# Attention bias as a factor behind exp, and one output-projection update in three moved to ACT and POOL

## Chip, cores and metric

One Trainium2 chip, all 8 cores. Each core runs the same program on one sample of the batch, with no exchange between cores. The metric is the device time of one execution, taken on the slowest core, in microseconds.

## What is computed

A two-layer backbone on 2048 latent tokens and 256 context tokens of width 1024. Each layer is a half SwiGLU, a token mixer, and a second half SwiGLU; each of the three is modulated per channel, gated, added to the residual `h` and closed by a LayerNorm. Both mixers are attention with 16 heads of 64 channels; all latent queries also read all context keys.

```
# mixer 0 (layer 0): 8 x 16 neighbourhood of a 32 x 64 grid, learned bias per head
s_win = q k^T * 64**-0.5 + bias          # bias is -1e30 outside the window
p = softmax(concat([s_win, s_ctx]));  y = (p v) @ w_o
# mixer 1 (layer 1): keys within +-128 tokens, rotary, one sink logit per head
s_win = where(|pos_q - pos_k| <= 128, q k^T * 64**-0.5, -1e30)
p = softmax(concat([s_win, s_ctx, sink]));  y = (p v) @ w_o
h = layer_norm(ALPHA * h + gate * y)
```

## The kernel before

**Layout.** The residual `hT` is kept in SBUF in f32, channels on partitions: 8 chunks `c` of 128 channels by five token tiles `t`, four of 512 latent tokens and one of 256 context tokens. `uT` is its modulated bf16 copy. Weights come through a ring of three slots of 8 KB per partition; `w_get` (L292) asks for the next group of weights and lets `w_issue_upto` (L282) write the DMAs of up to two groups more into POOL's queue (L288). A DMA into a slot waits for all readers of the slot's last content, and, since all DMAs of a group name the same slot, each waits for the landing of the one before it.

**Order.** Nothing is reordered by a planner. `Sched.op` (L84) appends an operation to its engine's list in program order and works out waits on other engines' counters from the `rd` and `wr` lists (L57). Every engine runs its own list in order.

**Mixer** (L833). Heads go in pairs, `pr` = 0 to 7, a pair filling 128 partitions. `qkv_pair` (L710) projects keys, values and queries; `KBD` and `VBD` hold the keys and values of both heads as a block diagonal, one block for 64 keys. `attention_pair` (L638) walks a flat list of items. An item is one block of 64 keys for a run of n queries of one tile: four context blocks without bias at n = 512, then the window blocks. In layer 0 a pair has 73 items, of which 53 have a bias: 11 of them at n = 512, and 6 each at 448, 384, 320, 256, 192, 128 and 64; in layer 1 it has 60 items, of which 44 have a mask: 16 at n = 320 with two masked edges of 63 columns, and 8, 8, 6, 6 at 256, 192, 128 and 64 with one edge.

For item x the order of issue is: exp on ACT from a PSUM bank into a bf16 buffer `PT` (L685), then on PE the scores of item x + `LA`, then on PE the two products of item x, the output with `VBD` (L693) and the row sums with a block of ones (L695). Four banks take scores (x mod 4), three `PT` buffers take probabilities (x mod 3), `LA` is 2. The bias is added on PE: after the score matmul (L666) a second one with the identity as weights adds the table of the ring slot (layer 0, n columns) or the mask `maskw` (layer 1, one or two of 63 columns) into the same bank (L669). At the end of each query tile ACT forms the reciprocal of the sums by Ln and Exp (L701, L704), and DVE writes the normalised output `OT` (L706).

**Output projection** (L864). After every second pair, 8 chunks times the tiles: two matmuls (L870, L872) into bank 4 or 5 in turn, and `z_update` (L520) on DVE, `h = bank * gate + h`, which frees the bank (L524). That is 40 updates in layer 0 and 32 in layer 1, three times a layer with this form (pairs 1, 3, 5); after pair 7 the projection runs in `tail_pipeline` with six banks and the LayerNorm behind it. `cnt["y"]` counts updates through the whole program. The FFN's projections use the same `z_update`. `mod_step` (L388) computes one piece of the modulation between the stages: a w_mod slot, 32 narrow matmuls (L401) and a DVE addition.

Of the kernel before, what the change touches and what calls it, by code (L numbers as in the profile page):

```python
# [6 lines left out]
F32 = mybir.dt.float32  # L7
BF16 = mybir.dt.bfloat16
AF = mybir.ActivationFunctionType
# [108 lines left out]
def build_program(stop=None):  # L118
# [28 lines left out]
    with es:  # L147
# [88 lines left out]
        def emit(sc, plan):  # L236
# [30 lines left out]
            R_rope = Res()  # L267
            R_rope2 = Res()
            R_mask = Res()

            def h_res(tiles, cs=range(KC)):
                return [R_h[c][t] for c in cs for t in tiles]
# [242 lines left out]
                                                       in_=hT[:, :, off:off + n]),  # L515
                           "outd", rd=[R_h[c][t] for c in range(KC)])

            cnt = {"sa": 0, "av": 0, "y": 0}

            def z_update(l, i, c, t, bank):  # L520
                off, n = TILES[t]
                s_ = 1 if t == 4 else 0
                hv = hT[:, c, off:off + n]
                sc.op("dve", lambda e: e.scalar_tensor_tensor(out=hv, in0=banks[bank][:, 0:n], scalar=Gcol[:, l, i, c, s_:s_ + 1],  # L524
                                                              in1=hv, op0=ALU.mult, op1=ALU.add),
                      rd=[R_bank[bank], R_cols[l][i], R_h[c][t]], wr=[R_h[c][t]])
# [111 lines left out]
            def attention_pair(l, pr, pl, si, qbanks):  # L638
                exp_scale = 1.0 if l == 0 else 0.125
                flat = []  # L640
                for qi, qb in enumerate(qbanks):
                    its = na_items(qb) if l == 0 else wa_items(qb)
                    for ii, it in enumerate(its):
                        flat.append((qi, qb, ii, len(its), it))
                nI = len(flat)
                sbank = [None] * nI

                def emit_qk(x):
                    qi, qb, ii, nits, (kt, q0, q1, bias) = flat[x]
                    bk = x % 4  # L650
                    sbank[x] = bk
                    qoff = TILES[qb][0]
                    n = q1 - q0

                    extra = []
                    if bias is not None:
                        if bias[0] == "tb":
                            extra.append((0, n, ring_view(si, 3072, [960])[:, bias[1]:bias[2]]))
                        else:
                            for (lo, hi) in ((0, 63), (257, 320)):  # L660
                                a_, b_ = max(bias[1], lo), min(bias[2], hi)
                                if a_ < b_:
                                    extra.append((a_ - bias[1], b_ - bias[1], maskw[:, a_:b_]))

                    def f(e):
                        last = e.matmul(banks[bk][:, 0:n], lhsT=KBD[:, kt, :], rhs=qT[:, qoff + q0:qoff + q1],  # L666
                                        start=True, stop=(len(extra) == 0))
                        for xi, (c0, c1, bap) in enumerate(extra):
                            last = e.matmul(banks[bk][:, c0:c1], lhsT=ident, rhs=bap, start=False,  # L669
                                            stop=(xi == len(extra) - 1))  # L670
                        return last
                    rd = [R_KBD[kt // 8], R_q[qb], R_cst]
                    if bias is not None:
                        rd.append(R_slot[si] if bias[0] == "tb" else R_mask)
                    sc.op("pe", f, rd=rd, wr=[R_bank[bk]])

                LA = 2
                for x in range(min(LA, nI)):
                    emit_qk(x)
                for x in range(nI):  # L680
                    qi, qb, ii, nits, (kt, q0, q1, bias) = flat[x]
                    n = q1 - q0
                    bk = sbank[x]
                    pb = x % 3
                    sc.op("act", lambda e, bk=bk, pb=pb, n=n: e.activation(out=PT[:, pb, 0:n], in_=banks[bk][:, 0:n],  # L685
                                                                           func=AF.Exp, scale=exp_scale),
                          rd=[R_bank[bk]], wr=[R_PT[pb]])
                    if x + LA < nI:
                        emit_qk(x + LA)
                    ob = 4 + 2 * (qi % 2)  # L690

                    def f(e, kt=kt, q0=q0, q1=q1, n=n, pb=pb, ob=ob, ii=ii, nits=nits):
                        e.matmul(banks[ob][:, q0:q1], lhsT=VBD[:, kt, :], rhs=PT[:, pb, 0:n],  # L693
                                 start=(ii == 0), stop=(ii == nits - 1))
                        return e.matmul(banks[ob + 1][:, q0:q1], lhsT=onesbd, rhs=PT[:, pb, 0:n],  # L695
                                        start=(ii == 0), stop=(ii == nits - 1))
                    sc.op("pe", f, rd=[R_VBD[kt // 4], R_PT[pb], R_cst], wr=[R_bank[ob], R_bank[ob + 1]])
                    if ii == nits - 1:
                        qoff, nq = TILES[qb]
                        escol = es_sb[:, pr:pr + 1] if l == 1 else zero_col[:, 0:1]  # L700
                        sc.op("act", lambda e, ob=ob, nq=nq, escol=escol: e.activation(  # L701
                            out=rsb[:, 0, 0:nq], in_=banks[ob + 1][:, 0:nq], func=AF.Ln, bias=escol),
                            rd=[R_bank[ob + 1], R_es], wr=[R_rsb[0]])
                        sc.op("act", lambda e, nq=nq: e.activation(out=rsb[:, 0, 0:nq], in_=rsb[:, 0, 0:nq], func=AF.Exp, scale=-1.0),  # L704
                              rd=[R_rsb[0]], wr=[R_rsb[0]])
                        sc.op("dve", lambda e, ob=ob, nq=nq, qoff=qoff: e.tensor_tensor(  # L706
                            out=OT[:, pl, qoff:qoff + nq], in0=banks[ob][:, 0:nq], in1=rsb[:, 0, 0:nq], op=ALU.mult),
                            rd=[R_bank[ob], R_rsb[0]], wr=[R_OT[pl][qb]])
# [124 lines left out]
            def mixer(l, ctx_out, nxt):  # L833
# [5 lines left out]
                if l == 1:  # L839
                    sc.dma("pool", lambda e: e.dma_start(out=ropeC[:], in_=rope_cs[:, 0, :]), "aux", wr=[R_rope])  # L840
                    sc.dma("pool", lambda e: e.dma_start(out=ropeS[:], in_=rope_cs[:, 1, :]), "aux", wr=[R_rope2])
                    sc.dma("pool", lambda e: e.dma_start(out=maskw[:], in_=wa_mask), "aux", wr=[R_mask])
                for pr in range(8):
                    if l == 0:
                        si = w_get(("qkv", l, pr), qkv_dmas(l, pr))
# [2 lines left out]
                    else:  # L848
# [4 lines left out]
                        si = w_get(("qkv", l, pr), qkv_dmas(l, pr))  # L853
                        qkv_pair(l, pr, si, qtiles, "q")
                    pl = pr % 2
                    attention_pair(l, pr, pl, si, qtiles)
                    mod_step()
                    if pl == 0:
# [5 lines left out]
                    def outproj(c, t, so=so, wo=wo, lastp=lastp):  # L864
# [7 lines left out]
                            return e.matmul(banks[bank][:, 0:n], lhsT=wo[:, 1, c * 128:(c + 1) * 128], rhs=OT[:, 1, off:off + n],  # L872
                                            start=False, stop=True)
                        sc.op("pe", f, rd=[R_slot[so], R_OT[0][t], R_OT[1][t]], wr=[R_bank[bank]])
                        z_update(l, i, c, t, bank)
                    if not lastp:
                        for c in range(KC):
                            for t in qtiles:
# [44 lines left out]
            return rec  # L923

        eps_col = sb("eps_col", [128, 1], F32)
        plan = emit(Sched(), None)
        sc = Sched()
        sc.sems = SEMS
# [130 lines left out]
```

How the kernel before makes its waits and increments, by code:

```python
    def replay(self, name, eng, final_waits=()):  # L108
        for waits, fn, sname, c in self.ops[name]:
            for en, v in waits:
                eng.wait_ge(self.sems[en], v)
            inst = fn(eng)
            inst.then_inc(self.sems[sname], self.step[sname])
        for en, v in final_waits:
            eng.wait_ge(self.sems[en], v)
```

## Time and profile before

| | us |
|---|---|
| runs shown | 4307.73 and 4676.21, median 4491.97 |
| profiled execution | 4287.46 |
| span of the profile, slowest core | 4285.9 (others 4267.5 to 4279.9) |
| PE busy | 3553.7 (83%) |
| DVE, ACT, POOL busy | 1682.0 (39%), 1330.0 (31%), 641.9 (15%) |
| granted TensorE clock, mean | 0.935 of 2.4 GHz |

The engines are PE (TensorE, matmul), ACT (ScalarE), DVE (VectorE), POOL (GpSimd) and SP. A row of the trace names line, engine, operation and tiles. A matmul's duration is from its start to its modelled end, while the next starts earlier; what it costs PE is the distance between starts. A row of the timeline gives the start, the length, and in brackets the idle time before it and who ended it; "x8" means eight instructions merged. The span starts with loads and layer 0's first FFN; layer 0's mixer stands at about 750 to 1660 us, layer 1's at about 2980 to 3700 us.

### The profile page before, as it was taken

To read this page: it belongs to the slowest core of one execution; us is meant where nothing else is said; L and a number is where in the kernel's file an instruction comes from. 1 tells how busy PE (TensorE), PEld (TensorE's weight loads), DVE (VectorE), ACT (ScalarE), POOL (GpSimd) and SP (SyncE) were. 2 spreads that over 40 slices of the span, in tenths; PEclk is the share of its full clock that TensorE was granted. 3 is DMA by queue.
4 is the path that set the end of the run, shared out by engine and by line. 5 is a ranking of instruction groups with operands and counts; after the bars stand their busy time and mean duration, and the time that the engine had idled before them with its cause. 6 is when DMAs were issued, how large, how long until landed. Compare 5 with 4: busy or idle time off the path is not lost.

```text
span 4285.9 us, 61250 instructions; the slowest of 8 cores (4267.5 to 4285.9 us)
## 1 busy us (share of the span) xinstructions
PE 3553.7 (83%) x21296; PEld 1725.3 (40%) x21296; DVE 1682.0 (39%) x2414; ACT 1330.0 (31%) x2630; POOL 641.9 (15%) x612
## 2 busy tenths in 40 slices
PE   1999995688888885999985999995888988599995
PEld 0444442454544541444431444441544544143331
DVE  1333337213122225333346333347342342534436
ACT  1111116453444465111117111116425326511016
POOL 2100006100000016000006000007100000600004
PEclk9999997899999996999997999997899999799997
DMA  8344442112222211222220222131111211022122
GB/s 169 55 67 61 60 61 29 20 27 29 30 26 33 38 21 20 30 33 32 28 33 10 30 30 30 23 32 17 16 15 13 21 14 21 11 39 40 25 30 79
DMA packets 226761, 149.87 MB, mean 35 GB/s; under 512 B 86560, under 2 KB 207776, under 8 KB 225440
## 3 DMA queue, kind: packets, MB, share of 16 engines
q0 software_dynamic: 219392, 127.99, 22.9%
q1 hardware_dynamic: 7072, 17.96, 1.2%
q8 instruction: 181, 2.97, 0.3%
q14 instruction: 116, 0.95, 0.1%
HBM read 265.52 MB, written 8.39 MB: 64 GB/s over the span
## 4 chain that ended last, share of the span: by engine, by line
PE 68%; DVE 14%; issue 7%; ACT 6%; POOL 3%; DMA 2%; DVEq 0%; ACTq 0%; SPq 0%; POOLq 0%
PE bank L566 15%; PE bank L570 15%; PE bank L596 10%; DVE hT L524 9%; PE bank L736 7%; PE bank L693 4%; PE bank L805 4%; PE bank L695 4%; DVE hT L505 4%; PE bank L666 3%; PE bank L669 2%; POOL hT L503 1%; POOL uT L458 1%; PE bank L870 1%; ACT arena L685 1%
## 5 line engine op out<-in xcount | busy, mean ns | idle before, releaser
L524 DVE SCALAR_TENSOR_TENSOR hT<-bank,Gcol,hT 128x512 f32<-128x512 f32 (+1 forms) x1200 | 820.3, 709 | 236.2 <-PE bank L596 175.2
L596 PE MATMUL bank<-arena,ring 128*128 128x512 bf16 (+1 forms) x3344 | 748.6, 363 | 136.9 <-DVE hT L524 122.4
L576 ACT ACTIVATE arena<-bank 128x512 f32<-128x512 f32 (+1 forms) x418 | 235.2, 563 | 1868.4 <-PE bank L570 1866.6
L566 PE MATMUL bank<-uT,ring 128*128 128x512 bf16 (+1 forms) x3344 | 745.0, 366 | 69.0 <-POOL uT L458 28.0
L570 PE MATMUL bank<-uT,ring 128*128 128x512 bf16 (+1 forms) x3344 | 737.3, 364 | 0.0
L578 DVE TENSOR_TENSOR arena<-bank,arena 128x512 bf16<-128x512 f32 (+1 forms) x418 | 271.4, 650 | 1129.7 <-ACT arena L576 1115.6
L596 PEld LDWEIGHTS bank<-arena,ring 128*128 128x128 bf16 x3344 | 284.2, 97 | 594.7 <-issue 385.7
L685 ACT ACTIVATE arena<-bank 128x512 bf16<-128x512 f32 (+7 forms) x1064 | 445.3, 442 | 251.3 <-PE bank L666 120.3
L566 PEld LDWEIGHTS bank<-uT,ring 128*128 128x128 bf16 x3344 | 325.5, 99 | 425.3 <-issue 93.8
L570 PEld LDWEIGHTS bank<-uT,ring 128*128 128x128 bf16 x3344 | 328.7, 98 | 342.0 <-issue 5.1
L693 PE MATMUL bank<-arena 128*128 128x512 bf16 (+7 forms) x1064 | 340.4, 320 | 120.3 <-ACT arena L685 118.4
L736 PE MATMUL bank<-uT,ring 128*128 128x512 bf16 (+1 forms) x1440 | 311.9, 378 | 65.7 <-ACT uT L453 47.6
L503 POOL TENSOR_TENSOR hT<-hT,mean_sb 128x512 f32<-128x512 f32 (+1 forms) x224 | 322.3, 1471 | 151.0 <-ACT mean_sb L485 150.9
L695 PE MATMUL bank<-arena,cst 128*128 128x512 bf16 (+7 forms) x1064 | 342.5, 323 | 0.0
L706 DVE TENSOR_TENSOR arena<-bank,arena 128x512 bf16<-128x512 f32 (+1 forms) x72 | 47.7, 662 | 742.3 <-ACT arena L704 742.3
L666 PE MATMUL bank<-arena 128*128 128x512 bf16 (+7 forms) x1064 | 319.4, 314 | 5.0 <-ACT arena L754 5.0
L505 DVE TENSOR_TENSOR hT<-hT,tmpA 128x512 f32<-128x512 f32 (+1 forms) x224 | 266.5, 1256 | 55.6 <-POOL hT L503 55.6
L288 POOL DMA_DIRECT2D ring<-ffn_w_in x96 | 84.8, 883 | 1170.2 <-PE bank L570 743.4
L736 PEld LDWEIGHTS bank<-uT,ring 128*128 128x128 bf16 x1440 | 142.3, 100 | 227.6 <-issue 82.4
L476 PE MATMUL bank<-zb,cst 128*128 128x512 bf16 (+1 forms) x224 | 102.7, 459 | 132.8 <-ACT zq L472 131.0
L805 PE MATMUL bank<-ring,uT 128*128 128x128 bf16 x3360 | 192.9, 221 | 0.0
L288 POOL DMA_DIRECT2D ring<-w_mod x36 | 32.9, 914 | 1066.8 <-PE bank L666 581.4
(80 smaller groups left out, 2518.0 us busy)
## 6 DMA issues: line engine op xcount, KB each, us to landing
ring<-ffn_w_in POOLq DMA_DIRECT2D x80, 512.0 KB, 5.9
ring<-w_mod POOLq DMA_DIRECT2D x36, 1024.0 KB, 10.4
ring<-ffn_w_out POOLq DMA_DIRECT2D x16, 1024.0 KB, 8.5
hT<-xT SPq DMA_DIRECT2D x8, 1024.0 KB, 23.4
outT<-hT SPq DMA_DIRECT2D x4, 2048.0 KB, 6.9
ring<-ffn_w_out POOLq DMA_DIRECT2D x8, 768.0 KB, 6.6
ring<-na_w_qkv POOLq DMA_DIRECT2D x24, 256.0 KB, 4.7
ring<-ffn_w_in POOLq DMA_DIRECT2D x16, 256.0 KB, 4.5
```

The lines of the kernel that those rows point to most:

```text
L503: sc.op("pool", lambda e, hv=hv: e.tensor_tensor(out=hv, in0=hv, in1=mean_sb[:, 0:n], op=ALU.subtract), rd=[R_mean, R_h[c][t]], wr=[R_h[c] ...
L505: sc.op("dve", lambda e, hv=hv: e.tensor_tensor(out=hv, in0=hv, in1=tmpA[:, 0:n], op=ALU.mult), rd=[R_tmpA, R_h[c][t]], wr=[R_h[c][t]])
L524: sc.op("dve", lambda e: e.scalar_tensor_tensor(out=hv, in0=banks[bank][:, 0:n], scalar=Gcol[:, l, i, c, s_:s_ + 1], in1=hv, op0=ALU.mult, ...
L566: e.matmul(banks[ba][:, 0:n], lhsT=wv[:, kc, 0, jj * 128:(jj + 1) * 128], rhs=uT[:, kc, off:off + n], start=(kc == 0), stop=(kc == KC - 1))
L570: last = e.matmul(banks[bv][:, 0:n], lhsT=wv[:, kc, 1, jj * 128:(jj + 1) * 128], rhs=uT[:, kc, off:off + n], start=(kc == 0), stop=(kc == ...
L596: last = e.matmul(banks[bank][:, 0:n], lhsT=wo[:, jl, c * 128:(c + 1) * 128], rhs=gT[:, jl, off:off + n], start=(jl == 0), stop=(jl == npa ...
L666: last = e.matmul(banks[bk][:, 0:n], lhsT=KBD[:, kt, :], rhs=qT[:, qoff + q0:qoff + q1], start=True, stop=(len(extra) == 0))
L685: sc.op("act", lambda e, bk=bk, pb=pb, n=n: e.activation(out=PT[:, pb, 0:n], in_=banks[bk][:, 0:n], func=AF.Exp, scale=exp_scale), rd=[R_b ...
L693: e.matmul(banks[ob][:, q0:q1], lhsT=VBD[:, kt, :], rhs=PT[:, pb, 0:n], start=(ii == 0), stop=(ii == nits - 1))
L695: return e.matmul(banks[ob + 1][:, q0:q1], lhsT=onesbd, rhs=PT[:, pb, 0:n], start=(ii == 0), stop=(ii == nits - 1))
L736: last = e.matmul(banks[bank][:, 0:n], lhsT=wf(kc), rhs=uT[:, kc, off:off + n], start=(kc == 0), stop=(kc == KC - 1))
L805: last = e.matmul(banks[b][:, k4 * 128:(k4 + 1) * 128], lhsT=uT[:, kc, 64 * m:64 * m + 128], rhs=wvv(kc), start=(kc == 0), stop=(kc == KC ...
```

## The change

- The bias matmuls on PE (L669) are gone. The tables are turned into factors: one exp on ACT over the 960 columns of each pair's table in the ring slot (layer 0, between the query projection and the attention), and one over `maskw` (layer 1, once). After each exp of an item with a bias, DVE multiplies `PT` in place by the table: n columns in layer 0, one or two pieces of 63 columns in layer 1.
- `LA` goes from 2 to 3. The numbers of banks and of `PT` buffers stay.
- In the output projections after pairs 1, 3 and 5, an update with `cnt["y"] % 3 == 0` is split: ACT writes bank times gate to one of two new f32 buffers `ytmp`, and POOL adds it to `hT`.

```
+            def z_update(l, i, c, t, bank, alt=False):
...
+                if alt:
+                    b = cnt["yt"] % 2
+                    cnt["yt"] += 1
+                    sc.op("act", lambda e: e.activation(out=ytmp[:, b, 0:n], in_=banks[bank][:, 0:n], func=AF.Identity,
+                                                        scale=Gcol[:, l, i, c, s_:s_ + 1]),
+                          rd=[R_bank[bank], R_cols[l][i]], wr=[R_ytmp[b]])
+                    sc.op("pool", lambda e: e.tensor_tensor(out=hv, in0=hv, in1=ytmp[:, b, 0:n], op=ALU.add),
+                          rd=[R_ytmp[b], R_h[c][t]], wr=[R_h[c][t]])
+                    return
...
-                        for xi, (c0, c1, bap) in enumerate(extra):
-                            last = e.matmul(banks[bk][:, c0:c1], lhsT=ident, rhs=bap, start=False,
-                                            stop=(xi == len(extra) - 1))
...
-                LA = 2
+                LA = 3
...
+                    if bias is not None:
+                        if bias[0] == "tb":
+                            ext = [(0, n, ring_view(si, 3072, [960])[:, bias[1]:bias[2]], R_slot[si])]
+                        else:
+                            ext = []
+                            for (lo, hi) in ((0, 63), (257, 320)):
+                                a_, b_ = max(bias[1], lo), min(bias[2], hi)
+                                if a_ < b_:
+                                    ext.append((a_ - bias[1], b_ - bias[1], maskw[:, a_:b_], R_mask))
+                        for (c0, c1, tab, rtab) in ext:
+                            sc.op("dve", lambda e, pb=pb, c0=c0, c1=c1, tab=tab: e.tensor_tensor(
+                                out=PT[:, pb, c0:c1], in0=PT[:, pb, c0:c1], in1=tab, op=ALU.mult),
+                                rd=[rtab, R_PT[pb]], wr=[R_PT[pb]])
...
+                    sc.op("act", lambda e: e.activation(out=maskw[:], in_=maskw[:], func=AF.Exp), rd=[R_mask], wr=[R_mask])
...
+                    if l == 0:
+                        tbv = ring_view(si, 3072, [960])
+                        sc.op("act", lambda e, tbv=tbv: e.activation(out=tbv, in_=tbv, func=AF.Exp),
+                              rd=[R_slot[si]], wr=[R_slot[si]])
                     attention_pair(l, pr, pl, si, qtiles)
...
-                        z_update(l, i, c, t, bank)
+                        z_update(l, i, c, t, bank, alt=(not lastp and cnt["y"] % 3 == 0))
...
+        ytmp = sb("ytmp", [128, 2, 512], F32)
```

## Rows read from the trace of the kernel before

**Rows 1.** Page, part 4: shares by engine of the chain that ended last.
```profile
PE 68%; DVE 14%; issue 7%; ACT 6%; POOL 3%; DMA 2%; DVEq 0%; ACTq 0%; SPq 0%; POOLq 0%
```

**Rows 2.** Busy us and instructions of each engine, PEclk, DMA share, GB/s, in four stretches.
```profile
908.70:960.20 51.50, 43.05 (x278) 24.07 (x279) 2.77 (x4) 37.05 (x81) 0.90 (x1) 0.96 0.06 8
3103.70:3140.70 37.00, 30.35 (x242) 18.60 (x241) 3.46 (x5) 27.08 (x66) 1.75 (x2) 0.91 0.15 16
962.00:993.40 31.40, 22.44 (x80) 5.40 (x81) 25.66 (x39) 0.00 (x0) 2.77 (x4) 0.93 0.39 44
3143.00:3168.00 25.00, 18.79 (x60) 3.98 (x61) 21.74 (x31) 0.00 (x0) 0.00 (x0) 0.93 0.00 0
```

**Rows 3.** Groups by form: busy us, mean ns of one, idle before.
```profile
L685 ACT ACTIVATE arena<-bank 128x512 bf16<-128x512 f32 x344 | 190.4, 593 | 139.6 <-PE bank L666 118.1 <-PE bank L669 14.5 <-PE bank L695 0.3
...
L669 PE MATMUL bank<-arena,cst 128*128 128x63 bf16 x480 | 75.1, 200 | 0.0
...
L706 DVE TENSOR_TENSOR arena<-bank,arena 128x512 bf16<-128x512 f32 x64 | 44.3, 692 | 721.6 <-ACT arena L704 721.6
...
L701 ACT ACTIVATE arena<-bank,zero_col 128x512 f32<-128x512 f32 x32 | 22.0, 687 | 20.3 <-PE bank L695 14.0 <-PE bank L666 6.4
...
L685 ACT ACTIVATE arena<-bank 128x64 bf16<-128x64 f32 x96 | 21.4, 222 | 9.5 <-PE bank L669 8.3 <-PE bank L666 0.3 <-PE bank L695 0.2
...
L382 DVE TENSOR_SCALAR hT<-hT 128x2304 f32<-128x2304 f32 x4 | 5.5, 1441 | 0.0
...
L706 DVE TENSOR_TENSOR arena<-bank,arena 128x256 bf16<-128x256 f32 x8 | 3.4, 425 | 20.7 <-ACT arena L704 20.7
```

**Rows 4.** Timeline of PE in the first attention tile, layer 0: start, us, idle before.
```profile
829.73 0.38 PE L669 MATMUL bank<-ring,cst 128*128 128x512 bf16 x1
...
830.60 0.38 PE L669 MATMUL bank<-ring,cst 128*128 128x512 bf16 x1
...
835.51 0.38 PE L693 MATMUL bank<-arena 128*128 128x512 bf16 x1 [1.92 <-ACT arena L685]
```

**Rows 5.** Timeline: one engine's start after another's end, layer 0.
```profile
831.13 0.93 ACT L685 ACTIVATE arena<-bank 128x512 bf16<-128x512 f32 x2 [0.27 <-PE bank L669]
...
834.25 0.63 ACT L704 ACTIVATE arena<-arena 128x512 f32<-128x512 f32 x1
...
834.98 0.69 DVE L706 TENSOR_TENSOR arena<-bank,arena 128x512 bf16<-128x512 f32 x1 [19.95 <-ACT arena L704]
...
959.12 0.38 ACT L685 ACTIVATE arena<-bank 128x256 bf16<-128x256 f32 x1 [0.24 <-PE bank L666]
...
959.65 0.35 PE L693 MATMUL bank<-arena 128*128 128x256 bf16 x1 [0.24 <-ACT arena L685]
...
964.03 0.58 PE L870 MATMUL bank<-arena,ring 128*128 128x512 bf16 x1 [0.15 <-DVE hT L524]
```

**Rows 6.** Timeline of POOL: issues ahead of an output projection, layer 0, then layer 1.
```profile
961.59 0.87 POOL L288 DMA_DIRECT2D ring<-na_w_qkv  x1 [4.70 <-PE bank L401]
...
972.37 0.89 POOL L288 DMA_DIRECT2D ring<-na_w_qkv  x1 [4.24 <-DMA ring<-na_w_qkv]
977.34 0.55 POOL L288 DMA_DIRECT2D ring<-na_tb  x1 [4.09 <-DMA ring<-na_w_qkv]
...
3109.28 0.87 POOL L288 DMA_DIRECT2D ring<-wa_w_perm  x1 [4.00 <-DMA ring<-wa_w_qkv]
```

**Rows 7.** Timeline of DVE in the output projection of layer 1.
```profile
3163.51 1.41 DVE L524 SCALAR_TENSOR_TENSOR hT<-bank,Gcol,hT 128x512 f32<-128x512 f32 x2 [0.19 <-PE bank L872]
3165.11 1.41 DVE L524 SCALAR_TENSOR_TENSOR hT<-bank,Gcol,hT 128x512 f32<-128x512 f32 x2 [0.19 <-PE bank L872]
```

**Rows 8.** Timeline of LayerNorm tails: POOL's two-input operation, and DVE's update beside it.
```profile
672.81 9.88 POOL L503 TENSOR_TENSOR hT<-hT,mean_sb 128x512 f32<-128x512 f32 x8
...
3660.41 5.35 DVE L524 SCALAR_TENSOR_TENSOR hT<-bank,Gcol,hT 128x512 f32<-128x512 f32 x8
...
3663.13 12.11 POOL L503 TENSOR_TENSOR hT<-hT,mean_sb 128x512 f32<-128x512 f32 x8
```

More of the change, by code:

```diff
@@ L269, in emit @@
             R_mask = Res()
+            R_ytmp = [Res(), Res()]
             def h_res(tiles, cs=range(KC)):
@@ L516, in ln_apply @@
                            "outd", rd=[R_h[c][t] for c in range(KC)])
-            cnt = {"sa": 0, "av": 0, "y": 0}
-            def z_update(l, i, c, t, bank):
+            cnt = {"sa": 0, "av": 0, "y": 0, "yt": 0}
+            def z_update(l, i, c, t, bank, alt=False):
                 off, n = TILES[t]
@@ L653, in emit_qk @@
                     n = q1 - q0
[L655 to L663, printed above, removed]
-                    def f(e):
-                        last = e.matmul(banks[bk][:, 0:n], lhsT=KBD[:, kt, :], rhs=qT[:, qoff + q0:qoff + q1],
-                                        start=True, stop=(len(extra) == 0))
-                        for xi, (c0, c1, bap) in enumerate(extra):
-                            last = e.matmul(banks[bk][:, c0:c1], lhsT=ident, rhs=bap, start=False,
-                                            stop=(xi == len(extra) - 1))
[L671 to L675, printed above, removed]
-                LA = 2
+                    def f(e):
+                        return e.matmul(banks[bk][:, 0:n], lhsT=KBD[:, kt, :], rhs=qT[:, qoff + q0:qoff + q1],
+                                        start=True, stop=True)
+                    sc.op("pe", f, rd=[R_KBD[kt // 8], R_q[qb]], wr=[R_bank[bk]])
+                LA = 3
                 for x in range(min(LA, nI)):
```

## The prediction

> **What bounds the kernel now.** First comes the chain that ended last: 68% of it is PE and 14% DVE [rows 1]. So I look where the change touches PE work, and where DVE holds PE. The windows by stage show that the attention stages have different limits: one pair of layer 0 takes 51.5 us, one of layer 1 takes 37.0 us, and DVE is nearly idle in both; in the output projections DVE is busy for 25.7 of 31.4 us and 21.7 of 25.0 us [rows 2].
>
> In layer 0's attention PE has no gaps inside a tile: from one 512-column bias matmul to the next there are 0.87 us for four matmuls, 0.215 us each, or 0.42 ns a column [rows 4]. ACT needs 593 ns for 512 columns and 222 ns for 64, so 0.169 + 0.83 ns a column [rows 3]. At each tile's end PE waits 1.92 us for Ln, Exp and the next exp [rows 4]. The change leaves that chain as it is, ahead of it too: the first four items of a tile have no bias.
>
> **Attention of layer 0.** Removed per pair: 53 bias matmuls, 16,384 columns (the n of the list in the kernel's description), 16,384 x 0.42 ns = 6.9 us; over eight pairs 55 us. That would be the gain if PE stayed the limit. But a multiplication on DVE now stands between exp and the product, and the number of `PT` buffers stays at three. So the three last items form a ring: exp(x) waits until the products of x-3 have read the buffer, then comes the multiplication, then the products of x. A larger `LA` gives the scores a lead, but does not open this ring. Its length for an item of n columns:
>
> - drain of the last product, 0.38 - 0.215 = 0.165 us [rows 4];
> - PE to ACT 0.15 (830.60 + 0.38 to 831.13), ACT to DVE 0.10 (834.25 + 0.63 to 834.98), DVE to PE 0.15 (the bracket at 964.03) [rows 5]; without the multiplication the last two are one step of 0.15, from 959.50 to 959.65 [rows 5];
> - exp 0.169 + 0.83 ns n, two products 0.84 ns n;
> - the multiplication. No row has it. Above: DVE's two-input rows, 692 ns at 512 and 425 at 256, so 0.158 + 1.04 ns n [rows 3]. Below: the same start price with 0.56 ns a column, from 1441 ns for 2304 columns in the one-input group at L382 [rows 3]. I take the lower end, since both operands have half the bytes of those of L706.
>
> The VectorE page of the Trainium skill (VectorE: DVE Perf Modes, section The perf-mode tier table) says that a two-input operation on bf16 in SBUF gives two elements a cycle, and any PSUM operand one. By it a 512-column multiplication would take some 0.42 us and the sum below would stay; were it wrong, the sum would be that of the upper end. No row of this trace shows which.
>
> The ring is then 0.89 us + 2.23 ns n, a third of that per item: 0.68 us at n = 512, 0.49 at 256, 0.345 at 64. PE's own time per item falls from 0.86 to 0.65, from 0.43 to 0.32, from 0.11 to 0.08 us. Before, the ring without the multiplication was (0.63 + 1.67 ns n)/3, which is 0.24 us at n = 64 and was the limit only below n = 192. The limit of each item, before to after: 512: 0.86 to 0.68; 448: 0.75 to 0.63; 384: 0.65 to 0.58; 320: 0.54 to 0.54; 256: 0.43 to 0.49; 192: 0.32 to 0.44; 128: 0.28 to 0.39; 64: 0.24 to 0.345. With 11 items at 512 and 6 of each other width: 11 x 0.18 + 6 x (0.12 + 0.07 + 0 - 0.06 - 0.12 - 0.11 - 0.105) = 2.0 - 1.2 = 0.8 us gained per pair. The larger `LA` lets neighbours of unlike width even each other out; I take 1.5 us, 12 us for eight pairs. At the upper end of the multiplication 16,384 x 0.48 ns / 3 = 2.6 us per pair are lost against that: 9 us slower for the eight. Bounds: 55 us gained, 9 us lost.
>
> The exp of the table stands on the path: it waits for the last query projection, which reads the slot, and the first attention exp is behind it on ACT. 960 columns are 0.169 + 0.80 = 0.97 us, of which the overlap with its neighbours takes some 0.1: 8 x 0.9 = 7 us. The exp of `maskw` is one instruction ahead of the first attention of layer 1 and costs nothing: until the mask has landed DVE waits for it anyway, and ACT has nothing due there.
>
> **Attention of layer 1.** Removed are 480 matmuls of 63 columns; their 200 ns are nearly all drain [rows 3], and at 0.42 ns a column they cost PE 0.03 us each, 1.8 us per pair. Added are 60 multiplications of 63 columns, about 0.158 + 0.065 = 0.22 us each; where two stand in line on one buffer, 0.10 lies between them. Limits per item, before to after: 320 (two edges): 0.46 to 0.60; 256: 0.35 to 0.46; 192: 0.31 to 0.42; 128: 0.28 to 0.39; 64: 0.24 to 0.35. With 16 and 28 items: 16 x 0.14 + 28 x 0.11 = 5.3 us per pair. Two things take from it. Evening out gives about 1 us, as above. And the granted clock is 0.91 in this stretch [rows 2], so for some of the time the array runs at 1.2 in place of 2.4 GHz and PE is later than my limit before, which hides part of the new latency: my limits give about 34 us for the pair against 37.0 in the row. I take 3.7 us, 30 us for eight pairs. Bounds: a gain of 8 x 1.8 = 14 us if DVE hides fully, a loss of 8 x 5.3 = 42.
>
> **Output projections.** Each bank goes round: two matmuls 0.43, drain 0.165, a hop of 0.1, the update, a hop of 0.15. The two banks make two updates in 1.60 us, 3163.51 to 3165.11 [rows 7], which leaves 0.75 for the update. DVE is busy for 1.41 of them, so the two banks are the limit, just ahead of DVE. The same round on ACT: an activation from PSUM with a pointer operand takes 0.687 us at 512 columns [rows 3]. Taking a third of the updates off DVE thus shortens the round by 0.06 in three: 216 updates x 0.8 us x 1% = 2 us; I take 3. POOL's part is off the path once it runs: 9.88/8 = 1.24 us for two f32 inputs [rows 8] against 2.4 us between two such updates. DVE isn't slowed by it: with POOL at work beside it eight updates still took 5.35 us, 0.67 each [rows 8].
>
> But POOL's queue is in order, and ahead of these additions stand the weights of the next pair. In layer 0 the three projection DMAs and the table DMA each wait for the landing of the one before: POOL issues them at 961.59, 967.26, 972.37 and 977.34 and is free at 977.9, while the projection starts at 962.0 [rows 6] (the second lies in the gap of the rows). The first addition can't start before 977.9. There are two `ytmp` buffers, so the third split update waits on ACT for the first addition, and with it its bank and then PE. In the first projection the count starts at a multiple of 3: split are updates 0, 3, 6; update 6 would be due at 962.9 + 6 x 0.78 = 967.6 and comes at 977.9 + 1.24 + 0.2 = 979.3: 11.7 us lost. The second starts at remainder 1 and the third at 2 (40 updates each), the third split update is then number 8 and 7; with the same spacing of DMAs I get 10 and 11 us. Sum 33 us. PE is idle for 10 us in each, so it restarts at the low clock, as it does at 964.03, where a matmul takes 0.58 in place of 0.38 [rows 5]: 4 us for three. In layer 1 the last DMA ahead of the projection is issued at 3109.28 [rows 6] and the projection starts at 3140.7: no stall there.
>
> **Sum.** -12 + 7 + 30 - 3 + 33 + 4 = +59; 3 more for the granted clock, since PE now has gaps within all attention tiles and the row with gaps (0.91) is below that without (0.96) [rows 2]. +62 us on the profiled execution's 4287.46 gives 4350 us, 1.4% slower. The runs shown are 4307.73 and 4676.21; their median 4491.97 is the mean of two unlike values, so I stay with the profiled execution, which is near the first.
>
> **Rivals.**
>
> - *PE stays the limit, the change does what it says.* DVE is idle in attention [rows 2], which speaks for it; the ring of three buffers speaks against it. -55 + 7 - 14 - 3 = -65 without a stall, 4223 us. It needs both the multiplication's latency and POOL's queue to cost nothing. With the stall -28, 4260 us. Together 7%.
> - *The ring as above, but no stall*, because the additions get ahead of the DMAs or the loads land sooner than 5 us each: 62 - 37 = +25, 4312 us. The queue's order speaks against it. 18%.
> - *A dearer multiplication.* At one element a cycle layer 0 loses 9 in place of gaining 12, and in layer 1 the full 5.3 us per pair count: 62 + 21 + 13 = +96, 4383 us. For it: no row shows the fast form. It decides beyond the 2% from a multiplication of about 0.65 us at 512 columns. 23%.
>
> The forecast itself has 52%, with its own range 4325 to 4375 us. The range for 8 in 10 is 4295 to 4435. A measurement of this kernel can tell about 2% from no change. Faster by over 2%: 3%, most of the first rival lying within 2%. Slower by over 2% (above 4373): the third rival and the upper tail of the forecast, 28%. Within 2%: 69%.
>
> **What the new profile would show.** A 512-column multiplication near 0.43 us (0.69 for the third rival). PE in attention waiting for DVE at L693 in most items with a bias, layer 0's tile shorter by under 1 us and layer 1's longer by about 1 us. POOL's first addition of each projection of layer 0 right behind the table's DMA, with a hole of about 11 us in DVE's updates; none in layer 1. The prediction is wrong if PE waits at tile ends only, if the hole is absent, or if L524 lengthens beside POOL's additions.

## The result, and the profile after

The change makes the kernel slower by half a per cent: the ratio of after to before is 1.0049, interval 1.0032 to 1.0066, about 21 us on 4290, inside the 2% that the forecast called no change but clear of the spread. The medians of all runs are 4410.21 us for after (43 runs) and 4338.77 us for before (42 runs); they hold runs in which a whole die was disturbed, and the ratio leaves those out. The profiled executions took 4315.44 us (span 4313.8) against 4287.46. The forecast was +62 us, to 4350, with 4325 to 4375 as its own range and 4295 to 4435 as the wide one. The direction and the wide range hold; the size is a third of the forecast.

The page of after, head and shares of the chain that ended last:

```profile
span 4313.8 us, 62399 instructions; the slowest of 8 cores (4295.6 to 4313.8 us)
...
PE 3513.0 (81%) x20392; PEld 1641.6 (38%) x20392; DVE 1863.4 (43%) x3246; ACT 1373.1 (32%) x2711; POOL 728.2 (17%) x684
...
PE 64%; DVE 14%; issue 8%; ACT 7%; DMA 4%; POOL 2%; DVEq 0%; ACTq 0%; SPq 0%; POOLq 0%
```

PE lost 41 us of busy time and the kernel is still longer, so the columns taken off PE were not the time. The shares hardly differ from [rows 1]; only stages tell where the time went. The windows of after that answer to [rows 2]: a pair of layer 0, a pair of layer 1, the first output projection of layer 0, one of layer 1 (columns as there):

```profile
912.40:963.00 50.60, 40.95 (x226) 18.39 (x226) 19.72 (x57) 36.96 (x82) 0.90 (x1) 0.93 0.04 4
3131.90:3169.00 37.10, 27.90 (x182) 14.00 (x181) 14.59 (x65) 26.67 (x66) 1.75 (x2) 1.00 0.15 15
964.80:1007.10 42.30, 24.50 (x86) 5.86 (x87) 17.82 (x26) 8.50 (x13) 16.73 (x16) 0.81 0.32 38
3170.00:3196.90 26.90, 18.95 (x61) 4.24 (x62) 16.07 (x22) 7.22 (x11) 12.63 (x10) 0.94 0.01 1
```

Two lines stand out. The projection of layer 0 grew from 31.6 to 42.3 us. And the pair of layer 1 is as long as before, at a granted clock of 1.00 where it was 0.91. Summed over all pairs and over the projections after pairs 1, 3 and 5, worked out from the first and last matmul of each stage on the slowest core:

| us | before | after | difference | forecast |
|---|---|---|---|---|
| layer 0, attention of 8 pairs | 413.0 | 398.9 | -14.1 | -12 + 7 |
| layer 0, 3 projections | 95.3 | 130.9 | +35.6 | +33 + 4 - 1.5 |
| layer 1, attention of 8 pairs | 298.9 | 299.2 | +0.3 | +30 |
| layer 1, 3 projections | 82.9 | 82.0 | -0.9 | -1.5 |
| granted clock | | | in the rows above | +3 |

The four differences make +21, the size of the ratio. The other 7 us between the two profiled executions lie outside these stages; 4.4 of them come before the first attention pair, which the change does not touch.

The new operations, in the groups by form of after:

```profile
L691 DVE TENSOR_TENSOR arena<-arena,ring 128x512 bf16<-128x512 bf16 x88 | 37.3, 425 | 21.0 <-ACT arena L678 18.1
...
L691 DVE TENSOR_TENSOR arena<-arena 128x63 bf16<-128x63 bf16 x480 | 88.9, 194 | 125.1 <-ACT arena L678 103.2 <-DVE arena L691 1.4 <-issue 0.3
...
L531 POOL TENSOR_TENSOR hT<-hT,ytmp 128x512 f32<-128x512 f32 x64 | 80.9, 1266 | 170.8 <-ACT ytmp L528 137.4 <-DVE arena L712 33.4
...
L528 ACT ACTIVATE ytmp<-bank,Gcol 128x512 f32<-128x512 f32 x64 | 43.9, 686 | 148.2 <-PE bank L883 90.8 <-POOL hT L531 57.3
...
L865 ACT ACTIVATE ring<-ring 128x960 bf16<-128x960 bf16 x8 | 8.0, 996 | 0.0
```

A multiplication takes 425 ns at 512 columns and 194 at 63, against 692 ns for the two f32 inputs of the same width in [rows 3], so the rival of the dearer multiplication falls. The Trainium skill's tier table (VectorE: DVE Perf Modes, section The perf-mode tier table), which gives two elements a cycle for this case, agrees with the 425 ns. The other prices came as taken: 1.266 us on POOL (1.24), 0.686 on ACT (0.687), 0.996 for the table (0.97).

The hole in layer 0's first projection: POOL's timeline from the last projection DMA to the first additions, ACT's split updates, the restart of PE, and the waits of the window:

```profile
975.82 0.88 POOL L289 DMA_DIRECT2D ring<-na_w_qkv  x1 [4.20 <-DMA ring<-na_w_qkv]
980.57 0.55 POOL L289 DMA_DIRECT2D ring<-na_tb  x1 [3.86 <-DMA ring<-na_w_qkv]
981.13 3.70 POOL L531 TENSOR_TENSOR hT<-hT,ytmp 128x512 f32<-128x512 f32 x3
```

```profile
967.92 0.69 ACT L528 ACTIVATE ytmp<-bank,Gcol 128x512 f32<-128x512 f32 x1 [3.80 <-PE bank L883]
970.70 0.69 ACT L528 ACTIVATE ytmp<-bank,Gcol 128x512 f32<-128x512 f32 x1 [2.09 <-PE bank L883]
982.50 0.69 ACT L528 ACTIVATE ytmp<-bank,Gcol 128x512 f32<-128x512 f32 x1 [11.11 <-POOL hT L531]
```

```profile
983.33 0.59 PE L881 MATMUL bank<-arena,ring 128*128 128x512 bf16 x1 [9.82 <-ACT ytmp L528]
```

This is the forecast's picture: two `ytmp` buffers are filled at 967.92 and 970.70; the third update stands on ACT until POOL, free of its DMAs at 981.12, has added the first; PE starts again 9.82 us late, and at 0.59 us a matmul in place of 0.38.

### The profile page after: what moved, and what is told of

The parts are those of the page before. It is cut to its first block, busy times and chain, and to the rows that moved or that the text cites. A ratio compares the mean times of both kernels' runs of the same rounds, so it can differ in the third digit from the quotient of the medians.

```text
span 4313.8 us, 62399 instructions; the slowest of 8 cores (4295.6 to 4313.8 us)
## 1 busy us (share of the span) xinstructions
PE 3513.0 (81%) x20392; PEld 1641.6 (38%) x20392; DVE 1863.4 (43%) x3246; ACT 1373.1 (32%) x2711; POOL 728.2 (17%) x684
## 4 chain that ended last, share of the span: by engine, by line
PE 64%; DVE 14%; issue 8%; ACT 7%; DMA 4%; POOL 2%; DVEq 0%; ACTq 0%; SPq 0%; POOLq 0%
PE bank L576 15%; PE bank L580 15%; PE bank L606 9%; DVE hT L534 8%; PE bank L742 7%; PE bank L811 4%; PE bank L699 4%; DVE hT L506 4%; PE bank L701 3%; PE bank L666 2%; ACT arena L678 2%; DMA ring<-na_w_qkv 2%; POOL hT L504 1%; PE bank L881 1%; DMA hT<-ctxT 1%
## 5 line engine op out<-in xcount | busy, mean ns | idle before, releaser
L534 DVE SCALAR_TENSOR_TENSOR hT<-bank,Gcol,hT 128x512 f32<-128x512 f32 (+1 forms) x1128 | 773.7, 709 | 317.3 <-PE bank L606 176.7
L606 PE MATMUL bank<-arena,ring 128*128 128x512 bf16 (+1 forms) x3344 | 744.9, 362 | 143.1 <-DVE hT L534 128.5
L588 DVE TENSOR_TENSOR arena<-bank,arena 128x512 bf16<-128x512 f32 (+1 forms) x418 | 271.4, 650 | 1131.3 <-ACT arena L586 1116.9
L678 ACT ACTIVATE arena<-bank 128x512 bf16<-128x512 f32 (+7 forms) x1064 | 433.8, 442 | 227.2 <-PE bank L666 165.1
L699 PE MATMUL bank<-arena 128*128 128x512 bf16 (+7 forms) x1064 | 329.9, 310 | 148.6 <-ACT arena L678 108.2
L701 PE MATMUL bank<-arena,cst 128*128 128x512 bf16 (+7 forms) x1064 | 330.3, 312 | 0.0
L666 PE MATMUL bank<-arena 128*128 128x512 bf16 (+7 forms) x1064 | 313.4, 308 | 7.4 <-ACT arena L760 5.0
L699 PEld LDWEIGHTS bank<-arena 128*128 128x128 bf16 x1064 | 104.5, 98 | 354.7 <-issue 309.2
L691 DVE TENSOR_TENSOR arena<-arena,ring 128x512 bf16<-128x512 bf16 (+7 forms) x424 | 135.2, 320 | 226.3 <-ACT arena L678 214.7
L881 PE MATMUL bank<-arena,ring 128*128 128x512 bf16 (+1 forms) x288 | 116.2, 404 | 103.1 <-DVE hT L534 50.4
```

Of the source, the lines that this page charges most:

```text
L588: sc.op("dve", lambda e, b=b, bv=bv, n=n, jl=jl, off=off: e.tensor_tensor(out=gT[:, jl, off:off + n], in0=banks[bv][:, 0:n], in1=sa[:, b, ...
L606: last = e.matmul(banks[bank][:, 0:n], lhsT=wo[:, jl, c * 128:(c + 1) * 128], rhs=gT[:, jl, off:off + n], start=(jl == 0), stop=(jl == npa ...
L666: return e.matmul(banks[bk][:, 0:n], lhsT=KBD[:, kt, :], rhs=qT[:, qoff + q0:qoff + q1], start=True, stop=True)
```

## The experiments

"Time" is the profiled execution's unless a ratio to before is given. Line numbers in the diffs are left out.

**1. No split** (after, the split updates put back on DVE).

```diff
-                        z_update(l, i, c, t, bank, alt=(not lastp and cnt["y"] % 3 == 0))
+                        z_update(l, i, c, t, bank, alt=False)
```

> The changed kernel with every output-projection update back on DVE; the rest of the change stays. Theory (the additions behind POOL's weight DMAs stall the three projections of layer 0, 42.3, 43.8 and 44.8 us against 31.6, 32.1 and 31.6 before): each goes back to about 32 us, the span falls by 35 us against the changed kernel and ends 10 to 15 us below the kernel before, ratio about 0.997. Rival (the projections are longer because three engines share the two banks, not because of the queue): they stay above 38 us in part, and the projections of layer 1 change as well.

Measured: 4280.09 us, ratio 0.9986 (0.9975 to 0.9996). The first projection of layer 0:

```profile
959.50:991.10 31.60, 22.58 (x83) 5.56 (x84) 25.79 (x39) 0.00 (x0) 2.38 (x4) 0.91 0.40 46
```

The projections are back at 31.6, 31.6 and 31.5 us; the split cost 35 us, all of it the stall. Without it the change is at best 0.25% faster than before, in place of the 25 us slower that my other terms give, so one of these was wrong by about 30 us. The attention of layer 1 takes 303.4 us here, 5 us more than before where the forecast had 30, which puts most of the error there.

**2. Split in layer 1 only** (as 1, but the split kept where POOL's queue has no waiting DMA).

```diff
+                        z_update(l, i, c, t, bank, alt=(l == 1 and not lastp and cnt["y"] % 3 == 0))
```

> The changed kernel with the split of updates only in layer 1, where POOL has no weight DMA ahead of the projection. If the stall is all that the split costs: as without any split, less 1 us (82.1 against 82.9 us in the three projections of layer 1), ratio about 0.997. If the split in itself saves what its removal from DVE suggested (DVE the limit), layer 1's projections are shorter by 5 us or more.

Measured: 4282.01 us, ratio 0.998 (0.9969 to 0.999). Layer 0's projections took 32.0, 31.9 and 32.6 us, layer 1's 27.3, 28.1 and 26.8, against 26.9, 26.9 and 27.7 with no split at all. There the split does no harm and gains nothing: DVE is busy for 16 in place of 22 us of a projection and the projection is no shorter, so DVE was not what held it.

**3. The lead `LA` alone**, before with 3 and after with 2.

```diff
-                LA = 2
+                LA = 3
```

```diff
-                LA = 3
+                LA = 2
```

> The kernel before with only LA = 3. Open is why the granted clock in the attention of layer 1 was 0.87 to 0.91 in every pair before and is 1.00 in seven of eight after. If the longer lead of the scores did it: the clock rises to about 1.00 here too, pairs of layer 1 fall from 37 to about 34 us, 25 us in all, ratio about 0.993. If it was the absence of the mask matmuls, or the slower pace that the multiplications set: the clock stays at 0.87 to 0.91 and the time within 5 us of the kernel before.

> The changed kernel with LA back at 2. The score of x then stands behind the products of x-3, so it joins the ring of exp, multiplication and products: I expect layer 0 pairs about 2.5 us longer than in the changed kernel (49.8 to 52.5) and layer 1 pairs about 2 us longer (37.4 to 39.4), 35 us in all, ratio about 1.013. If the lead is what keeps the clock at 1.00 in layer 1, the granted clock there falls to 0.9 as well and the pairs are longer by 4 us or more.

Measured: before with 3 took 4276.45 us; layer 0's attention 408.7 (-4), layer 1's 285.6 (-13), at a clock that stayed at 0.86 to 0.95 in all eight pairs of layer 1 on the slowest core. After with 2 took 4372.15 us; layer 0's attention 426.5 (+28), layer 1's 322.9 (+24). So without the larger lead the change would be 2% slower than before, and the lead is worth 17 us without the multiplications and 52 with them. Who holds the output product at L699, in its idle time by releaser, after and then after with `LA` 2:

```profile
  DVE arena L691: 25.9, 91
```

```profile
  DVE arena L691: 50.2, 180
```

With the multiplications in the loop the lead covers more than without them. What it is worth at full clock in layer 1 other cores show, where some pairs had 1.00: a pair of before took 33.9 us (core 2), one of before with 3 took 32.4 (core 5):

```profile
3212.50:3246.40 33.90, 27.25 (x242) 17.54 (x241) 3.46 (x5) 26.89 (x66) 5.27 (x6) 1.00 0.38 25
```

```profile
3202.30:3234.70 32.40, 26.23 (x242) 17.18 (x241) 3.46 (x5) 26.57 (x66) 5.26 (x6) 1.00 0.39 26
```

**4. Six, and four, `PT` buffers** (after without split; experiment 1 has three).

```diff
-        PT = aview(o, [3, 512]); o += 3 * 512
+        PT = aview(o, [6, 512]); o += 6 * 512
...
-            R_PT = [Res() for _ in range(3)]
+            R_PT = [Res() for _ in range(6)]
...
-                    pb = x % 3
+                    pb = x % 6
```

> The changed kernel without the split and with six PT buffers in place of three. Theory (the ring of three buffers through exp, multiplication and products is what sets the pace of the items with a bias): with six the ring no longer closes, a pair of layer 0 falls by about 4 us (50.3 to 46) and one of layer 1 by 2 to 3 us (37.9 to 35), 50 us in all, ratio to the kernel before about 0.987. Rival (PE waits for each multiplication because of its latency from exp, whatever the buffers, or ACT sets the pace): under 1 us a pair, ratio 0.998 as without the split.

> The changed kernel without the split and with four PT buffers in place of six. By the ring, four buffers give a quarter in place of a third of 0.89 us + 2.23 ns n per item: 0.51 us at 512, 0.37 at 256, 0.26 at 64, so PE is the limit down to about 200 columns and only narrow items are still held: pairs of layer 0 at 43.6 to 44.5 us, of layer 1 at 33.5 to 34.5, and a span within 10 us of the one with six. If the gain of six came from something else (ACT running far ahead over the tile end), four are clearly worse: over 46 and 35 us.

Measured: 4209.99 us with six (no interval), 4197.45 us and a ratio of 0.9778 (0.9737 to 0.9819) with four. Attention fell from 402.2 and 303.4 us to 349.3 and 268.1 (six), 353.4 and 273.4 (four). With six, the wait at L699 and a pair of layer 1:

```profile
  DVE arena L691: 2.3, 9
```

```profile
3006.70:3040.10 33.40, 26.50 (x182) 13.95 (x181) 14.18 (x65) 25.57 (x66) 5.27 (x6) 1.00 0.38 25
```

The ring of three buffers is confirmed: opening it takes 79 to 88 us from the attention, and one buffer more does nearly all of it. Not all of that is the ring's own length: layer 0's pairs went from a clock of 0.92 to 0.97 (experiment 1) to 1.00 in all eight (six buffers). At full clock a pair of layer 0 went from 47.5 us (experiment 6, whose layer 0 is that of experiment 1) to 43.5, one of layer 1 from 37.4 to 33.4: 64 of the 88 us are the ring, the rest is clock. The order of the two totals is not shown: in the attention six buffers are 9 us shorter than four, and the 4209.99 is one run alone.

**5. Six buffers without the multiplications** (before, `LA` 3, six buffers, bias on PE).

```diff
-                LA = 2
+                LA = 3
...
-                    pb = x % 3
+                    pb = x % 6
```

> The kernel before with LA = 3 and six PT buffers, all biases on PE. It tells what the six buffers are worth without a multiplication. By my rows the ring without it limits only items under 192 columns, so under 0.5 us a pair: as with LA = 3 alone at the full clock, layer 0 about 49 us, layer 1 about 33.5. On the clock: full in attention if the deeper buffers keep it up, 0.9 in layer 1 if only the multiplications do.

Measured: ratio 0.9948 (0.9919 to 0.9978), the profiled execution 4320.31 us and the shortest run 4261.97. In the profiled one the slowest core, core 3, was granted 0.81 from 100 to 450 us, in the first FFN, where core 4 had 1.00, and began its first pair 61 us later; that is ahead of the attention and has nothing to do with the buffers. Attention took 405.9 and 277.7 us; with three buffers (experiment 3) 408.7 and 285.6. At full clock a pair of layer 1 went from 32.4 to 31.8 us. Without the multiplication the ring hardly binds, so the buffers in experiment 4 paid because of it. Nor did they raise the clock: 0.86 to 0.95 in all eight pairs of layer 1 on the slowest core. This kernel's layer 1 also shows what the granted clock is worth, since nothing but the clock differs between these pairs of one core (core 4):

```profile
3034.20:3069.40 35.20, 29.03 (x242) 18.26 (x241) 3.46 (x5) 25.67 (x66) 5.27 (x6) 0.90 0.36 24
3083.00:3119.80 36.80, 30.56 (x241) 19.45 (x239) 3.46 (x5) 26.29 (x66) 1.75 (x2) 0.86 0.16 16
3192.00:3223.80 31.80, 25.63 (x242) 16.91 (x241) 3.46 (x5) 25.50 (x66) 5.26 (x6) 1.00 0.39 27
...
3346.50:3379.90 33.40, 27.23 (x242) 17.69 (x241) 3.46 (x5) 25.49 (x66) 5.26 (x6) 0.95 0.38 25
```

31.8, 33.4, 35.2, 36.8: each step down of the mean clock costs 1.6 to 1.8 us, which is one more stretch at 1.2 GHz, as the timeline of before shows further on.

**6. No mask in layer 1** (after without split; neither matmul nor multiplication adds the mask, so layer 1's edge blocks are computed unmasked and that work is missing).

```diff
-                    if bias is not None:
+                    if bias is not None and l == 0:
```

> The changed kernel without the split; in layer 1 the mask is left out altogether, neither matmul nor multiplication. It prices the 480 multiplications and tells what sets the granted clock of layer 1. Theory (ring): pairs of layer 1 at the full clock are 31 to 32 us, against 37.3 with the multiplications. On the clock: if it was the mask matmuls that went with the low clock, it is 1.00 as in the changed kernel; if the slower, steadier pace of the multiplications kept it up, it falls to about 0.9 as in the kernel before and with LA = 3 alone, and the pairs are 33 to 35 us.

Measured: ratio 0.9932 (0.9894 to 0.997). Layer 1's attention took 271.1 us against 303.4 with the multiplications. The second pair of layer 0, then the first, second and fifth of layer 1:

```profile
947.20:994.70 47.50, 38.19 (x224) 17.10 (x225) 19.74 (x57) 36.75 (x82) 0.90 (x1) 1.00 0.01 2
...
3075.60:3110.70 35.10, 28.58 (x182) 15.45 (x181) 3.46 (x5) 26.21 (x66) 5.27 (x6) 0.90 0.36 24
3124.30:3159.10 34.80, 28.42 (x182) 15.67 (x181) 3.46 (x5) 26.34 (x66) 1.75 (x2) 0.90 0.16 16
...
3385.40:3417.30 31.90, 25.22 (x182) 14.24 (x181) 3.46 (x5) 25.86 (x66) 5.26 (x6) 1.00 0.39 26
```

With three buffers, a lead of 3 and full clock a pair is 31.9 us with no mask at all, 32.4 with the mask on PE (experiment 3) and 37.4 with it on DVE (experiment 1). The 60 mask matmuls of a pair cost 0.5 us, not the 1.8 of the forecast, and the multiplications in a ring of three cost 5.5. And the low clock is back, at 0.90 to 0.95 in seven of eight pairs, with PE's instructions the same as in experiment 1: the mask matmuls are not needed to bring it on, and taking the multiplications out is enough.

**7. Late epilogue** (before with `LA` 3; Ln, Exp and the normalisation of a tile are issued three items later, so that the next tile's exps go first).

```diff
-                        sc.op("act", lambda e, ob=ob, nq=nq, escol=escol: e.activation(
...
+                        late.append((x + 3, (qb, ob)))
+                    while late and (late[0][0] <= x or x == nI - 1):
+                        epilogue(*late.pop(0)[1])
```

> The kernel before with LA = 3 and with Ln, Exp and the normalisation of a query tile issued three items later, behind the first exps of the next tile. Theory (PE idles 1.9 us at each tile end since these two activations stand ahead of the next exp on ACT; 9 such places per two pairs, 56 in all without the last tile of a pair): about 1.3 us each, 75 us, ratio to the kernel before about 0.98, and the granted clock in attention near 1.00, since the low stretches follow these gaps. Rival: another wait takes the place, ratio 0.995 as with LA = 3 alone.

Measured: 4187.76 us, ratio 0.9795 (0.9719 to 0.987). Attention took 366.8 and 244.4 us, 42 and 41 below experiment 3's. A pair of layer 0 and one of layer 1:

```profile
901.50:947.20 45.70, 41.17 (x272) 22.99 (x272) 2.75 (x4) 36.33 (x81) 0.90 (x1) 1.00 0.02 3
...
3051.90:3082.30 30.40, 26.72 (x242) 17.19 (x241) 3.46 (x5) 26.04 (x66) 1.75 (x2) 1.00 0.19 19
```

PE's gap at a tile's start in layer 1 is 1.05 us in place of 1.98, and the clock is 1.00 in all 16 pairs. The gaps by themselves are the smaller part in layer 1: its pair at full clock was 32.4 us (experiment 3) and is 30.4 now, while the mean pair of experiment 3 was 35.7; the rest is clock.

**8. Late epilogue and six buffers** (experiment 4's six, with 7's epilogue).

```diff
-                    pb = x % 3
+                    pb = x % 6
...
+                        late.append((x + 3, (qb, ob)))
```

> The changed kernel without the split, with six PT buffers and the late epilogue. If ring and tile end are separate costs, their gains add: 50 us and 75 us below the changed kernel without the split, ratio to the kernel before about 0.97. If ACT becomes the limit (about 30 us of work in a pair of layer 0 and 23 in one of layer 1 when it runs back to back), less.

Measured: 4150.25 us, no interval. Attention took 324.6 and 249.0 us, all at 1.00. Against experiment 7, with the matmuls but three buffers, layer 0 is 42 us shorter and layer 1 is 5 us longer. For layer 0 the share of the buffers alone was not run with this epilogue; for layer 1 the next experiment has it.

**9. The parts that paid** (factor on DVE in layer 0, mask on PE in layer 1, six buffers, `LA` 3, late epilogue, no split).

```diff
+                    if bias is not None and l == 1:
...
+                                extra.append((a_ - bias[1], b_ - bias[1], maskw[:, a_:b_]))
...
+                            last = e.matmul(banks[bk][:, c0:c1], lhsT=ident, rhs=bap, start=False,
...
-                    if bias is not None:
+                    if bias is not None and l == 0:
...
-                    sc.op("act", lambda e: e.activation(out=maskw[:], in_=maskw[:], func=AF.Exp), rd=[R_mask], wr=[R_mask])
```

> A combination: layer 0 with the factor on DVE, layer 1 with the mask back on PE, six PT buffers, LA = 3, late epilogue, no split. From the stages: pairs of layer 0 at 40.5 us as with six buffers and the late epilogue, pairs of layer 1 at 30.5 us as with the mask on PE and the late epilogue, projections as before: about 5 us under the 4150 us of the kernel with factors in both layers, ratio to the kernel before about 0.967. If the multiplications of layer 1 are wholly hidden by six buffers, nothing is gained by taking them back to PE: within 2 us of 4150.

Measured: 4137.81 us, ratio 0.9669 (0.9608 to 0.973), faster than either kernel. Attention took 324.6 and 234.4 us, so with six buffers and this epilogue the mask on PE beats the multiplications by 15 us in layer 1: six buffers hide much of them, not all. A pair of layer 0 and one of layer 1:

```profile
898.80:939.50 40.70, 35.05 (x219) 18.36 (x219) 19.20 (x57) 34.94 (x82) 0.90 (x1) 1.00 0.02 2
...
3009.40:3038.60 29.20, 25.76 (x242) 16.94 (x241) 3.46 (x5) 25.26 (x66) 1.75 (x2) 1.00 0.19 19
```

## Why the prediction was right or wrong

The forecast is 41 us above the measured +21. The step that failed is the term of +30 for the attention of layer 1, with the +3 for the clock: a latency was added to a row at a granted clock of 0.91 as if that clock would stay, and it rose to 1.00; measured is +0.3. Layer 0's ring, taken 9 us too dear, is most of the rest.

**POOL's queue: right.** +33 and +4 were forecast, the projections grew by 10.7, 11.7 and 13.2 us, 35.6 in all, and experiment 1 takes them away. The order of the three (11.7, 10, 11) was not met, the sum was. The rival without a stall falls with it.

**The split's own gain: small as said.** -1.5 for layer 1, measured -0.9, and experiment 2 cannot tell it from nothing.

**The multiplication: right.** 0.42 to 0.45 us was taken at 512 columns, 425 ns is measured.

**The ring in layer 0: right in kind, too dear.** The term was -12, and +7 for the table, so -5; measured is -14.1. The distance from one Ln to the next, at full clock, went from 11.97 to 11.62 us in the inner tiles and from 11.50 to 10.87 in the last, "under 1 us" as said. The gain of 1.5 us a pair was mis-sized: the net per pair is 1.8, and with the table's 0.9 us paid out of it the ring gave up to 2.7. The rival that PE stays the limit falls: its 55 us were nearly there, but only experiment 4, by opening the ring, got them (at full clock 49.6 us a pair before, 43.5 with six buffers, 49 us for eight).

**The ring in layer 1: right at full clock, and wrong in how it was added.** Here are three Ln of a pair of before, then three of after; the distance between two is a tile:

```profile
3111.36 0.69 ACT L701 ACTIVATE arena<-bank,es_sb 128x512 f32<-128x512 f32 x1 [0.62 <-PE bank L695]
...
3121.98 0.69 ACT L701 ACTIVATE arena<-bank,es_sb 128x512 f32<-128x512 f32 x1 [0.60 <-PE bank L695]
...
3130.97 0.69 ACT L701 ACTIVATE arena<-bank,es_sb 128x512 f32<-128x512 f32 x1 [0.60 <-PE bank L695]
```

```profile
3089.80 0.69 ACT L707 ACTIVATE arena<-bank,es_sb 128x512 f32<-128x512 f32 x1 [0.91 <-PE bank L701]
...
3099.60 0.69 ACT L707 ACTIVATE arena<-bank,es_sb 128x512 f32<-128x512 f32 x1 [0.87 <-PE bank L701]
...
3109.40 0.69 ACT L707 ACTIVATE arena<-bank,es_sb 128x512 f32<-128x512 f32 x1 [0.91 <-PE bank L701]
```

Before has tiles of 10.62 and 8.99 us, after 9.80 and 9.80. From the clean 8.99 the ring adds 0.81, "longer by about 1 us" as forecast; but the 10.62 has vanished. It was a tile with a stretch at 1.2 GHz behind the gap at its start, as PE's timeline of before shows: 0.63 us for 512 columns until 3116.94, then 0.38:

```profile
3113.40 0.50 PE L693 MATMUL bank<-arena 128*128 128x512 bf16 x1 [1.97 <-ACT arena L685]
3113.69 0.63 PE L695 MATMUL bank<-arena,cst 128*128 128x512 bf16 x1
...
3116.53 0.57 PE L693 MATMUL bank<-arena 128*128 128x512 bf16 x1
3116.94 0.38 PE L695 MATMUL bank<-arena,cst 128*128 128x512 bf16 x1
```

After has a gap of the same length at the same place, and PE goes on at full clock:

```profile
3252.30 0.38 PE L699 MATMUL bank<-arena 128*128 128x512 bf16 x1 [1.85 <-ACT arena L678]
3252.52 0.38 PE L701 MATMUL bank<-arena,cst 128*128 128x512 bf16 x1
```

A pair at 0.91 holds two such stretches. The pair of before without one, on core 2, took 33.9 us (experiment 3), and after's seven at full clock, 37.24 on the mean, are 3.3 above it: the multiplications add about 5.0 (32.4 to 37.4, both with a lead of 3) and the lead takes off 1.5. The forecast had both numbers, "about 34 us for the pair" and 3.7, but added the 3.7 to the 37.0 of the low-clock row, as if the stretches stayed. Before has six pairs at 0.91 and two at 0.87, which is 18 stretches and 298.9 - 8 x 33.9 = 27.7 us, after has one (a pair at 0.96, 1.3 us). So the latency cost 8 x 3.34 = 26.7 us and the clock gave back 27.7 - 1.3 = 26.4: the measured difference is +0.3 where the forecast had +30. The same holds for "3 more for the granted clock, since PE now has gaps": in layer 1 the clock rose, which gave back those 26 us. In layer 0 it fell from a mean of 0.96 to 0.945, so there the sign was right. The forecast wrote that the low clock "hides part of the new latency"; the measurement is that in the kernel with the new latency the low clock was gone. No run ties the two sizes to each other, so their near equality counts as luck.

**What the forecast looked for and did not find.** PE waits for DVE at L699 in 91 recorded cases, not "in most items with a bias" (776): the ring also shows as ACT waiting for a buffer and DVE waiting for exp, and a ring has no one place where it is waited for. POOL does not slow DVE beside it: in after's projections an update beside one of POOL's additions took 750 ns (77 of them), one with POOL idle 746 (51). The forecast's row for this was weaker than it says, since POOL's 12.11 us at 3663.13 cover only the second half of DVE's 5.35 us at 3660.41 [rows 8].

**What stays open.** Why the multiplications keep the clock up. That they do is no accident of the slowest core. Counted over all eight cores, 64 pairs of layer 1 in each kernel, with PE's median gap at a tile's start on the slowest core (both worked out from the traces, pair by pair):

| kernel | gap, us | pairs at 1.00 |
|---|---|---|
| before | 1.97 | 7 |
| before, `LA` 3 (experiment 3) | 1.98 | 24 |
| the same, six buffers (experiment 5) | 1.98 | 9 |
| no mask (experiment 6) | 1.98 | 4 |
| after | 1.92 | 55 |
| after, `LA` 2 (experiment 3) | 1.92 | 34 |
| no split; split in layer 1 (experiments 1, 2) | 1.92 | 47; 49 |
| four; six buffers (experiment 4) | 1.92 | 61; 63 |
| late epilogue (experiment 7) | 1.05 | 64 |

So with gaps of nearly the same length the kernels with multiplications hold the clock in 34 to 63 pairs and those without in 4 to 24, and the same program falls on either side. With the gap cut to half the low clock is gone. It is not the mask matmuls (experiment 6), not the buffers (experiment 5), and a slower pace does not explain it either: the pairs of experiment 4 at 33.4 us had 1.00, those of before, slower at 33.9 us even at full clock, had it in 7 of 64. What it is in the multiplications was not found; a run that delays PE by other means was not made.

## What to carry to other kernels

A step inserted between producer and consumer costs nothing on an idle engine only if the buffers between them cover it: count the ring before counting the engine's load, and try one more buffer first. Compute put on an engine's queue behind DMA issues that wait for one another waits for the last landing. And a cost is added to a stage's row at full clock, not to one at a low clock: work out what the low-clock stretches cost by themselves, and ask whether they stay.

## What the runs showed of the hardware that was not expected

- With a gap of 1.9 to 2.0 us at each tile's start in both, PE was granted 0.91 in a pair of layer 1 before and 1.00 after, where the items wait for the multiplications, and the pair took the same time. After's row is the second of the windows above; this is before's:

```profile
3103.70:3140.60 36.90, 30.32 (x241) 18.54 (x239) 3.46 (x5) 27.08 (x66) 1.75 (x2) 0.91 0.15 16
```

- The 60 matmuls of 63 columns of a pair cost 0.5 us, 8 ns each: 32.4 us with them and 31.9 without, at full clock with three buffers and a lead of 3, though the profile lists 200 ns for each [rows 3].
- Moving Ln and Exp three items back, with the lead of 3, took 46 us from layer 0's attention and 54 from layer 1's, of the kernel before (the lead alone 4 and 13), and the clock of 0.87 to 1.00 became 1.00 in every pair.
